# Spreading the sample's chain of the first mixer pass over more units of a decoder-layer kernel

## What was changed

The sample's exponentials keep their unit; the vector work on its keys is cut into three parts in units (1, 3), (1, 4) and (1, 5), the transpose of its keys is issued from ScalarE in (1, 7), the scores move to (1, 12), the inner outputs to (1, 13), and the states to (1, 14), (2, 1), (2, 4), (2, 7), (2, 10), (3, 0), (3, 4), (3, 7). The order of the DMA queue and of GpSimd stays.

```diff
-SAMPLE_AT = {"A": ((1, 8), (1, 10), (2, 0), (2, 6), (2, 8), (2, 10), (3, 0), (3, 7)),
+SAMPLE_AT = {"A": ((1, 14), (2, 1), (2, 4), (2, 7), (2, 10), (3, 0), (3, 4), (3, 7)),
...
-        if (it, u) in ((1, 6), (5, 3)):
+        if (it, u) in ((1, 12), (5, 3)):
             out.append(("ssc", pass_of(it)))
-        if (it, u) in ((1, 7), (5, 4)):
+        if (it, u) in ((1, 13), (5, 4)):
             out.append(("sintra", pass_of(it)))
...
                         else:
                             exps_s()
-                            turn_sample("A")
+                    if it == 1 and u == 7:
+                        turn_sample("A")
...
-            def qk_s():
-                e.wait_ge(s["exs"], 1)
...
+            def qk_s(part):
+                if part == 0:
+                    # elS, qS
...
+                if part == 1:
+                    # ob, rs (four heads)
...
+                if part == 2:
+                    # kteS, kdS
...
                             scan_s()
-                            qk_s()
+                    if it == 1 and 3 <= u < 6:
+                        qk_s(u - 3)
```

More of the change, by code:

```diff
@@ new lines, in qk_s @@
+            def qk_s(part):
+                if part == 0:
+                    e.wait_ge(s["exs"], 1)
+                    e.wait_ge(s["ea"], EV[0, "q", "s"][1])
+                    e.tensor_copy(out=elS[:].rearrange("p h j -> p (h j)"), in_=oS[:, 7:512:8]).then_inc(s["els"], 1)
+                    e.tensor_tensor(out=qS[:].rearrange("p h t -> p (h t)"), in0=ob[1][:], in1=oS, op=ALU.mult).then_inc(s["qs"], 1)
+                if part == 1:
+                    e.wait_ge(s["exs"], 2)
+                    e.scalar_tensor_tensor(out=ob[0][:], in0=ob[0][:], scalar=1.0, in1=rs[1][:], op0=ALU.subtract,
+                                           op1=ALU.mult).then_inc(s["ks0"], 1)
+                    e.wait_ge(s["ks0"], 1)
+                    for h in range(4):
+                        r = e.tensor_scalar(out=rs[1][:, hs(h)], in0=ob[0][:, hs(h)], scalar1=aN[:, h:h + 1], scalar2=None, op0=ALU.mult)
+                    r.then_inc(s["ks0"], 1)
+                if part == 2:
+                    e.wait_ge(s["ks0"], 2)
+                    e.wait_ge(s["els"], 1)
+                    e.tensor_tensor(out=kteS["A"].rearrange("p h (j t) -> p (h j) t", t=8), in0=rs[1][:].rearrange("p (n t) -> p n t", t=8),
+                                    in1=elS[:].rearrange("p h j -> p (h j)")[:, :, None].to_broadcast([128, 64, 8]),
+                                    op=ALU.mult).then_inc(s["ktes"], 1)
+                    e.tensor_copy(out=kdS["A"].rearrange("p h t -> p (h t)"), in_=rs[1][:]).then_inc(s["kds"], 1)
```

## What the kernel has to compute

```python
f = lb + (1.0 - lb) * sigmoid(fa)
q, k, v, logf = silu(qa), 1.0 - f, ia, log(f)       # 4 heads of 128
b = cumsum(logf, axis=2)                            # inside a chunk; the sample has one chunk of 8
q_dec = q * exp(b); k_dec = k * exp(-b); k_to_end = k * exp(b_last - b)
scores = where(causal, q_dec @ k_dec.T, 0)
intra = scores @ v
chunk_kv = k_to_end.T @ v
inter = q_dec @ s0                                  # s0: 16 sequences x 4 heads x 128 x 128
s_new = exp(b_last) * s0 + chunk_kv
o = intra + inter
```

## Baseline

| | |
|---|---|
| time, median of 3 runs | 1170.61 us |
| profiled execution | 1165.68 us, span 1164.1 us (slowest core; cores 1155.2 to 1164.1) |
| TensorE matmul busy | 995.9 us (86%) |
| VectorE busy | 698.1 us (60%) |
| ScalarE busy | 347.6 us (30%) |
| GpSimd busy | 315.8 us (27%) |
| shares of the chain that ended last | PE 54%, DVE 18%, issue 8%, ACT 6%, DMA 6%, POOL 4% |

### Its profile

One profiled execution on the slowest core, in us unless ns is written; L12 is line 12 of the kernel. 1 busy time (PEld: TensorE's weight loads), 2 busy tenths in 40 slices (PEclk: granted clock), 3 DMA queues, 4 the chain that ended last, 5 costly groups with the idle time before them and its releaser, 6 DMA issues.

```text
span 1164.1 us, 17414 instructions; the slowest of 8 cores (1155.2 to 1164.1 us)
## 1 busy us (share of the span) xinstructions
PE 995.9 (86%) x5121; PEld 487.8 (42%) x5220; DVE 698.1 (60%) x1235; ACT 347.6 (30%) x587; POOL 315.8 (27%) x267
## 2 busy tenths in 40 slices
PE   3968677777988986789999998899999998999857
PEld 1534333333534443334445444344454453444433
DVE  0278758778577777688964346453443444676665
ACT  1545444525456463331211111011111111322322
POOL 5425342302443222023244002212012000333334
PEclk9989889989999999899999999899999999999989
DMA  9715252519453452367666201515014000233333
GB/s 295 246 23 154 87 212 73 177 28 209 115 139 88 125 157 83 73 152 166 173 151 209 81 1 51 167 43 176 1 25 143 1 10 9 53 85 95 96 95 96
DMA packets 94588, 126.95 MB, mean 109 GB/s; under 512 B 57632, under 2 KB 63136, under 8 KB 94496
## 3 DMA queue, kind: packets, MB, share of 16 engines
q1 hardware_dynamic: 40608, 112.45, 30.9%
q10 hardware_dynamic: 53888, 13.38, 7.3%
HBM read 94.61 MB, written 17.83 MB: 97 GB/s over the span
## 4 chain that ended last, share of the span: by engine, by line
PE 54%; DVE 18%; issue 8%; ACT 6%; DMA 6%; POOL 4%; ACTq 2%; DVEq 1%; SPq 0%; POOLq 0%
PE psb L1526 12%; PE psb L1517 11%; PE psb L1540 11%; PE psb L552 8%; PE psb L1494 5%; DVE R L1751 2%; DVE st L1686 2%; DMA stage<-w_out 2%; DVE R L1702 2%; POOL rs L1804 2%; ACTq L1618 2%; PE psb L610 2%; ACT hb L1609 2%; DVE Z L982 1%; DMA stage<-wl 1%
## 5 line engine op out<-in xcount | busy, mean ns | idle before, releaser
L1540 PE MATMUL psb<-wds,actb 128*128 128x512 bf16 x729 | 180.2, 384 | 20.8 <-DVE R L1751 11.3
L1740 DVE TENSOR_TENSOR actb<-sgt,psb 128x512 bf16<-128x512 f32 (+2 forms) x110 | 66.7, 606 | 214.0 <-PE psb L1526 175.4
L1517 PE MATMUL psb<-hT,wgs 128*128 128x512 bf16 (+2 forms) x864 | 181.0, 350 | 6.2 <-ACT sgt L1633 5.2
L1526 PE MATMUL psb<-hT,wus 128*128 128x512 bf16 (+2 forms) x870 | 180.0, 349 | 3.2 <-DVE R L1675 2.6
L1633 ACT ACTIVATE sgt<-psb 128x512 f32<-128x512 f32 (+2 forms) x110 | 58.7, 533 | 369.6 <-PE psb L1517 340.0
L1751 DVE TENSOR_TENSOR R<-psb,R 128x512 f32<-128x512 f32 x204 | 136.9, 687 | 38.6 <-PE psb L1540 31.2
L1517 PEld LDWEIGHTS psb<-hT,wgs 128*128 128x128 bf16 x880 | 86.4, 99 | 90.0 <-issue 10.8
L1804 POOL TENSOR_TENSOR rs<-t2a,cm 128x1 f32<-128x1 f32 x34 | 44.2, 1300 | 285.7 <-DVE t2a L1691 285.7
L1526 PEld LDWEIGHTS psb<-hT,wus 128*128 128x128 bf16 x880 | 86.5, 98 | 80.0 <-issue 5.6
L552 PE MATMUL psb<-R,wA 128*128 128x512 bf16 x371 | 95.9, 407 | 25.8 <-POOL wA L231 19.6
L1540 PEld LDWEIGHTS psb<-wds,actb 128*128 128x128 bf16 x748 | 72.7, 99 | 107.6 <-issue 30.8
(11 more groups left out here) (177 smaller groups left out, 1317.5 us busy)
## 6 DMA issues: line engine op xcount, KB each, us to landing
stage<-wl SPq DMA_DIRECT2D x22, 512.0 KB, 5.2
stage<-wd SPq DMA_DIRECT2D x22, 512.0 KB, 5.3
stage<-wg SPq DMA_DIRECT2D x20, 512.0 KB, 5.1
stage<-wu SPq DMA_DIRECT2D x20, 512.0 KB, 5.4
xsl<-xp SPq DMA_DIRECT2D x16, 512.0 KB, 5.4
yp<-R SPq DMA_DIRECT2D x16, 512.0 KB, 2.9
stage<-xT SPq DMA_DIRECT2D x12, 512.0 KB, 6.6
R<-wl SPq DMA_DIRECT2D x10, 512.0 KB, 8.4
```

The source lines that it names most:

```text
L1517: r = e.matmul(ps[B_G][:, 0:n], lhsT=wgs[G % 2][:, k, hs(c)], rhs=hT[:, k, t0:t0 + n], start=(k == 0), stop=(k == 7))
L1526: r = e.matmul(ps[bank][:, 0:n], lhsT=wus[G % 2][:, k, hs(c)], rhs=hT[:, k, t0:t0 + n], start=(k == 0), stop=(k == 7))
L1540: r = e.matmul(ps[B_D[q]][:], lhsT=actb[(G * NB + b) % 2][:, c, hs(t - BTILES[b][0])], rhs=wds[G % 2][:, c, half(q)], start=(c == 0), stop ...
L1740: e.tensor_tensor(out=actb[(G * NB + b) % 2][:, c, 0:n], in0=sgt[m % 2][:, 0:n], in1=ps[u_bank(G, m)][:, 0:n], op=ALU.mult).then_inc(s["ac ...
```

## A guess before measuring

Where the change acts, TensorE was taken to set the pace while waiting for the engines beside it. The terms, 9 - 3 - 6 + 2 - about 2 us, summed to nothing: 1170.5 us, range 1162 to 1181.

## Measured

The kernel needs nearly the same time, 0.31% more.

The change makes the kernel slightly slower: 1172.31 us against 1168.36 us (medians of 20 runs each), a ratio of 1.0031 with a 95% interval of 1.0020 to 1.0043, so about 3.6 us. The profiled execution has a span of 1168.1 us on its slowest core, core 7 (cores 1161.6 to 1168.1).

The account below looks back on a forecast made before the run.

Parts of the forecast that it names:

- The gain in iteration 1: Units (1, 3) to (1, 12): cutting the keys saves 5 to 7 us, moving scores and two states perhaps 2 more; about 7 us earlier.
- The wait for block 2: Before unit (2, 0): inputs queued behind state 0's store, casts end near 119, TensorE idle some 18 us, start 9 us later.
- What comes back: Iteration 2: about 3 us of waits go in (2, 1), about 6 us around (2, 10), against a new wait near (2, 7).
- A state more in (3, 4), where VectorE is full, costs about 2 us.: Iteration 3, unit (3, 4): an added sample state costs about 2 us because VectorE is full there.
- The slow products: Matrix products at half speed, such as 3.57 us against 1.89 after the waits in (1, 3); about 2 us saved.
- The sum: All terms to the kernel's time: 9 - 3 - 6 + 2 - about 2 us, nothing, so 1170.5 us.

## Looking back

### Why the prediction was right in its mechanism and wrong in its sum

The change loses 3.6 us (1172.31 us, 1.0031 of before). The main cause is that the first store of a sample state stands in the DMA queue ahead of the last inputs of block 2. The change moves state 0 from unit (1, 8) to unit (1, 14), these inputs, which stand behind its store, go out later with it, and TensorE stands still 18.18 us before unit (2, 0) (17.4 to 18.4 us over the eight cores). With everything of the change kept and only those two loads put ahead of the store, the kernel took 1161.71 us, 0.9922 of before. With only the keys cut up and the states left where they were it took 1159.73 us (0.9901); with only the places changed, 1181.95 us (1.0092). So the gain comes with the cut of the keys, and the new places of the states show no further gain in time even where their wait is taken away.

The forecast had this wait and expected the gains to cancel it, for 1170.5 us in a range of 1162 to 1181, with a chance of 0.37 for a slower kernel. What it missed is a second, smaller loss. Point by point:

- **The gain in iteration 1.** Forecast: unit (1, 12) about 7 us earlier, 5 to 7 of it from the keys and 2 from the places. Measured on core 7: 11.36 us; with the keys cut up alone 6.08, with the places changed alone 5.07. Too small.
- **The wait for block 2.** Forecast: TensorE stands still some 18 us, and unit (2, 0) starts 9 us later than before. Measured: 18.18 us, and 6.48 us later; the difference is the larger gain ahead of it. From VectorE's last update of state 0 to the end of the casts 13 us were forecast and 13.6 measured. Right.
- **What comes back.** Forecast: about 3 us in (2, 1), because the other engines catch up, and about 6 us at the later states of iteration 2, against a new wait near (2, 7). Measured on core 7: 5.29 us between (2, 0) and (2, 2), and 4.80 us between (2, 2) and (2, 12), with new waits of 1.22 and 2.87 us for GpSimd in (2, 7). Right in kind: 10.1 us in sum on core 7 and 7.5 us in the mean of the cores, against 9.
- **The step that failed: "A state more in (3, 4), where VectorE is full, costs about 2 us."** Iteration 3 took 59.31 us from (3, 0) to (4, 0) on core 7, against 52.49 before: 6.82 us, and 5.3 us in the mean of the cores. With states 6 and 7 moved three units later the same stretch took 54.04 us and the kernel 1170.21 us, 0.9997 of before, so 5.27 of the 6.82 us (3.6 of the 5.3) belong to that place. The premise was wrong: VectorE is busy for 63% of the stretch from (3, 2) to (3, 8) with the state in it, and was for 71% before. What the runs show is a matter of place: a state among the scores and the key-value products writes the same two PSUM banks, and TensorE waits 2.87, 1.22 and 0.57 us for VectorE while VectorE waits 1.80 and 0.71 us for TensorE. On core 7 the first of these waits is also followed by a product of 2.98 us instead of 1.89; on four of the eight cores that product runs at the full clock. That the shared banks and not only the order of the work make the waits is read from the kernel's text and was not tested by itself.
- **The slow products.** Forecast: about 2 us saved. No run shows this saving: between (1, 0) and (4, 0) TensorE was busy from 1.4 us less to 0.8 us more than before on cores 1, 3, 5 and 7, whose records of it are complete. The slow product of unit (1, 4) went, and others came, 3.31 us after the long wait and 2.98 us in (3, 4) on core 7.
- **The sum.** It came to nothing, 1170.5 us. The terms read from core 7 give -11.36 + 17.84 - 5.29 - 4.80 + 1.90 + 6.82 = +5.11 us, the mean over the cores +4.2 us and the times 1.0031, about 3.6 us. In the mean of the cores the state in (3, 4) cost 3.3 us more than forecast and the slow products did not save their 2, while unit (2, 0) came 3 us earlier than forecast. That the point lay within 2 us of the result is in part the luck of such errors cancelling, and of the kernel before coming out at 1168.36 us in 20 runs where three had given 1170.61. With state 6 out of that place the kernel did come to "no change" (0.9997).

### What to carry to other kernels

Before moving work later, look for what stands behind it in the in-order queues: here a store of 512 KB held two loads that the next block needed, and the 44.4 us of waiting at that store before the change, on core 7, were the warning. Moving the loads ahead of the store, at no cost in work, turned a loss of 0.3% into a gain of 0.8%. When a piece is put among others, ask which PSUM bank it shares with them: here both engines waited at the turns, and VectorE was idle for over a third of that stretch. And read more than one core: core 7, the slowest after the change, showed no wait in (2, 10), while the other seven kept 0.7 to 5.3 us of it.

### What the runs showed of the hardware

- TensorE's granted clock drops in the long wait and the next product pays for it: it took 3.31 us where products take 1.89, and the rows from 117.59 on run at a granted clock of 0.64 of full speed until 121.6. The view of windows on core 7 after, with the columns us, busy time (and number) of TensorE, weight loads, VectorE, ScalarE and GpSimd, granted clock, DMA share and GB/s:

```profile
99.12:117.50 18.38, 0.30 (x2) 0.01 (x1) 10.25 (x20) 4.05 (x7) 6.46 (x4) 0.62 0.52 129
117.59:121.60 4.01, 4.01 (x10) 1.47 (x11) 0.00 (x0) 0.00 (x0) 0.00 (x0) 0.64 0.00 0
```

  Here 0.62 and 0.64 are means over stretches in which both levels occur, 1.2 and 2.4 GHz. The Trainium skill, in "TensorE: Matmul & The Clock Gate", section "What's actually happening", says that the throttled state is the default and that activity releases it; the trace agrees, with 3.31 us for the first product after the wait and 1.89 us for the second.
- Idle time is not all loss. The 18.18 us of TensorE let VectorE and ScalarE work off their backlog: in the stretch from (2, 0) to (2, 12) VectorE was then busy for 23.1 us, and for 31.9 us with the loads put ahead of the store (core 7). That stretch took 46.7 us after the wait and 49.7 us without it in the mean of the cores (44.70 and 52.21 us on core 7). Of the 15.9 us by which unit (2, 0) came earlier without the wait, 10.5 us were left at (4, 0).
